# Scores of cached index keys: quadrant dots, a one-group lag and transposes two groups ahead

## The diff under test

The dots of one sample and one of the two stacked keys are now a matmul of 64 rows (the key's half of the partitions) by 64 columns. Four of them, one for each quadrant of the array, replace two 128x128 matmuls with half-zero weights; `QB` shrinks to 64 columns a sample and isn't cleared any more. A dots bank now holds one key parity of both samples, the samples in its two partition halves. The head sums take 128 rows and 64 columns each, parity 0 in one column half and parity 1 in the other, and run one group behind the dots. The transposes run two groups ahead. The relus' results and the dots' banks are double (`RL`, `DOTS`). The loops over groups are written out on TensorE, ScalarE and VectorE; the copies of scores come one group after they were.

```diff
-        RL = [at(kg2 + b * 512, 512) for b in range(2)]
+        RL = [[at(kg2 + r * 512, 512), at(kg2 + 2112 + r * 512, 512)] for r in range(2)]
+        DOTS = [[BK[2], BK[5]], [BK[3], BK[6]]]
...
-                def scores(j, final):
-                    for g in range(4):
-                        for hh in range(2):
-                            pe.wait_ge(s_kte[hh], j * 4 + (g + 1))
-                        for bb in range(2):
-                            pe.wait_ge(s_rle[bb], j * 4 + g)
-                            last = pe.matmul(BK[2 + bb], QB[:, 2 * g + bb, :],
-                                             KT[g % 2][:, :, bb * N_PAGES:(bb + 1) * N_PAGES], start=True, stop=True)
-                            last.then_inc(s_dotp[bb], 1)
-                        if g < 3:
-                            transpose_keys(j, g + 1)
-                        elif not final:
-                            transpose_keys(j + 1, 0)
-                        for bb in range(2):
-                            pe.wait_ge(s_rle[bb], j * 4 + (g + 1))
-                            ...
-                            last = pe.matmul(BK[4], CM[:, 2 * g + bb, :], RL[bb], start=(g == bb == 0), stop=(g == 3 and bb == 1))
-                            last.then_inc(s_cmb[bb], 1)
+                def key_dots(n):
+                    for hh in range(2):
+                        pe.wait_ge(s_kte[hh], n + 1)
+                    for par in range(2):
+                        if n >= 2:
+                            pe.wait_ge(s_rle[par], n - 1)
+                    for bb in range(2):
+                        for par in range(2):
+                            rows = slice(par * DI, par * DI + DI)
+                            to = (bb ^ par) * NS
+                            last = pe.matmul(DOTS[par][n % 2][to:to + NS, :], QB[rows, 2 * (n % 4) + bb, :],
+                                             KT[n % 2][rows, :, bb * N_PAGES:(bb + 1) * N_PAGES], start=True, stop=True)
+                            if bb:
+                                last.then_inc(s_dotp[par], 1)
+
+                def combine_heads(n):
+                    ...
+                    for par in range(2):
+                        pe.wait_ge(s_rle[par], n + 1)
+                        last = pe.matmul(BK[4][par * NS:par * NS + NS, :], CM[:, par, n % 4, :], RL[par][n % 2],
+                                         start=(n % 4 == 0), stop=(n % 4 == 3))
+                        last.then_inc(s_cmb[par], 1)
...
+                transpose_keys(1)
                 pe.wait_ge(s_qb, 1)
-                with pe.Fori(0, 7) as j:
-                    scores(j, False)
-                scores(7, True)
+                for n in range(N_KEYS):
+                    key_dots(n)
+                    if n:
+                        combine_heads(n - 1)
+                    if n + 2 < N_KEYS:
+                        transpose_keys(n + 2)
+                combine_heads(N_KEYS - 1)
...
-                own(dve.memset(QB, 0.0))
...
-                for b in range(DEC_B):
-                    last = dve.tensor_scalar(CM[:, b, :], CM[:, b, :], WCOL[:, b:b + 1], None, ALU.mult)
+                for par in range(2):
+                    for half in range(2):
+                        rows = slice(half * NS, half * NS + NS)
+                        factor = WCOL[rows, :].rearrange("p (g b) -> p g b", b=2)[:, :, half ^ par:(half ^ par) + 1]
+                        last = dve.tensor_tensor(CM[rows, par], CM[rows, par], factor.to_broadcast([NS, 4, NS]), ALU.mult)
...
-                with dve.Fori(0, 7) as j:
-                    for g in range(1, 4):
-                        keys_out(j, g)
-                    keys_out(j + 1, 0)
-                    scores_out(j)
-                ...
+                for n in range(1, N_KEYS):
+                    keys_out(n)
+                    if n % 4 == 1 and n > 4:
+                        scores_out(n // 4 - 1)
                 scores_out(7)
```

More of the change, by code:

```diff
@@ L117, in shape_constants @@
     r = np.arange(P)
-    col = np.arange(DEC_B * P)
-    cb, cpar, cb2, ct = col // P, (col % P) // NS, (col % NS) // DEC_T, col % DEC_T
-    comb = ((r[:, None] // NS == cpar) & (r[:, None] % DEC_T == ct) & (cb == cb2)).astype(np.float32)
+    col = np.arange(DEC_B * NS)
+    cpar, cg, cb2, ct = col // (4 * NS), col // NS % 4, (col % NS) // DEC_T, col % DEC_T
+    comb = ((r[:, None] % DEC_T == ct) & (cb2 == 2 * cg + (r[:, None] // NS ^ cpar))).astype(np.float32)
     onehot = np.zeros((N_BUCKETS, REV), np.float32)
@@ L262, in program @@
         SC = at(z, SCW)
-        QB = at(z + SCW, 1024).rearrange("p (b n) -> p b n", n=P)
-        CM = at(z + SCW + 1024, 1024).rearrange("p (b n) -> p b n", n=P)
+        QB = at(z + SCW, 512).rearrange("p (b n) -> p b n", n=NS)
+        CM = at(z + SCW + 512, 512).rearrange("p (r g n) -> p r g n", r=2, n=NS)
         CV = [at(z + b * SEQ, SEQ) for b in range(4)]
         Q2 = VST[0]
-        KT = [at(z + SCW + 2048 + b * 1024, 1024).rearrange("p (o n) -> p o n", n=P) for b in range(2)]
+        KT = [at(z + SCW + 1024 + b * 1024, 1024).rearrange("p (o n) -> p o n", n=P) for b in range(2)]
         assert SCW + 4096 <= KD * T
@@ L368, in program @@
         U0 = (3, 3)
+        N_KEYS = 32
         class Own:
@@ L420, in _ @@
                 sp.wait_ge(s_full[1], 3)
-                sp.dma_start(CM, a["COMB"]).then_inc(s_cmd, 16)
+                sp.dma_start(CM.rearrange("p r g n -> p (r g n)"), a["COMB"]).then_inc(s_cmd, 16)
                 sp.wait_ge(s_free[1], 3)
@@ L607, in _, with transpose_keys @@
                 last.then_inc(s_sm, 1)
-                def transpose_keys(j, g):
-                    pe.wait_ge(s_pg[g], j * 16 + 16)
+                def transpose_keys(n):
+                    pe.wait_ge(s_pg[n % 4], n // 4 * 16 + 16)
                     for hh in range(2):
-                        pe.wait_ge(s_kte[hh], j * 4 + g)
+                        if n:
+                            pe.wait_ge(s_kte[hh], n)
                         for q in range(4):
-                            last = pe.transpose(BK[hh][:, q * P:(q + 1) * P], PG[g][:, 4 * hh + q, :], ident)
+                            last = pe.transpose(BK[hh][:, q * P:(q + 1) * P], PG[n % 4][:, 4 * hh + q, :], ident)
@@ L615, in transpose_keys @@
                         last.then_inc(s_ktp, 1)
-                def scores(j, final):
-                    for g in range(4):
-                        for hh in range(2):
-                            pe.wait_ge(s_kte[hh], j * 4 + (g + 1))
-                        for bb in range(2):
-                            pe.wait_ge(s_rle[bb], j * 4 + g)
-                            last = pe.matmul(BK[2 + bb], QB[:, 2 * g + bb, :],
-                                             KT[g % 2][:, :, bb * N_PAGES:(bb + 1) * N_PAGES], start=True, stop=True)
-                            last.then_inc(s_dotp[bb], 1)
-                        if g < 3:
-                            transpose_keys(j, g + 1)
-                        elif not final:
-                            transpose_keys(j + 1, 0)
-                        for bb in range(2):
-                            pe.wait_ge(s_rle[bb], j * 4 + (g + 1))
-                            if g == bb == 0:
-                                pe.wait_ge(s_cm, 1)
-                                pe.wait_ge(s_sce, j)
-                            last = pe.matmul(BK[4], CM[:, 2 * g + bb, :], RL[bb], start=(g == bb == 0), stop=(g == 3 and bb == 1))
-                            last.then_inc(s_cmb[bb], 1)
@@ new lines, in combine_heads @@
+                def combine_heads(n):
+                    if n == 0:
+                        pe.wait_ge(s_cm, 1)
+                    if n % 4 == 0 and n:
+                        pe.wait_ge(s_sce, n // 4)
+                    for par in range(2):
[3 more added lines that the diff above has]
+                        last.then_inc(s_cmb[par], 1)
@@ L638, in _ @@
                 pe.wait_ge(s_free[1], uses[1])
-                transpose_keys(0, 0)
+                transpose_keys(0)
                 pe.wait_ge(s_wl, 1)
                 pe.matmul(BK[7][:, 0:DEC_B], WLT[0:NS, :], C("BEQ", NS, DEC_B), start=True, stop=True).then_inc(s_wcolp, 1)
+                transpose_keys(1)
                 pe.wait_ge(s_qb, 1)
-                with pe.Fori(0, 7) as j:
-                    scores(j, False)
-                scores(7, True)
+                for n in range(N_KEYS):
+                    key_dots(n)
+                    if n:
+                        combine_heads(n - 1)
+                    if n + 2 < N_KEYS:
+                        transpose_keys(n + 2)
@@ L785, in _ @@
                 act.activation(smw[:, NT + 1, :], BK[6][:, (NT + 1) * 16:(NT + 2) * 16], ACT.Copy).then_inc(s_smc, 1)
[L787 to L792, removed]
+                for n in range(N_KEYS):
+                    for par in range(2):
+                        if n >= 2:
+                            act.wait_ge(s_cmb[par], n - 1)
```

(35 more changed lines are left out.)

## The program it belongs to

```python
D_IDX, H_IDX, PAST_LEN, PAGE_SIZE = 64, 8, 8192, 128
k_idx_past = cache_idx_k[layer, page_table].reshape(b, past, D_IDX)
dots  = jnp.einsum('bthd,bsd->bths', q_idx, k_idx_keys) * (D_IDX ** -0.5)
score = jnp.einsum('bths,bth->bts', jax.nn.relu(dots), w_idx)
_, idx = lax.top_k(score, 256)          # then softmax attention over the gathered keys
```

## The kernel as it stood

| what | value |
|---|---|
| median of the runs | 2608.48 us |
| the profiled execution's span | 2640.8 us (the profiled execution has no time of its own beside it) |
| first to last matmul of the cached-key dots (L623) | 101.4 to 238.1 us |
| TensorE busy, 119 to 136, 136 to 153, ... 221 to 238 us | 17.00 of 17.00 us in each |
| VectorE busy there, of 17 us | 5.61 to 5.85 us |
| ScalarE busy there, of 17 us | 4.54 to 4.78 us |
| relu on ScalarE (L792), 128x512 | 64 times, mean 598 ns |
| granted TensorE clock there | 1.00 |
| DMA there | share 0.40 to 0.43, 116 to 123 GB/s |
| TensorE busy over the whole span | 2442.9 us (93%) |

### Its profile

How to read it: one execution, slowest core, us unless ns; L and a number is a source line. 1 busy time by engine, 2 the same in 40 slices (tenths; PEclk the granted TensorE clock), 3 DMA queues, 4 the chain that set the end, 5 groups by cost and what they waited for, 6 DMA issues and landing times. The chain is left out here.

```text
span 2640.8 us, 38151 instructions
## 1 busy us (share of the span) xinstructions
PE 2442.9 (93%) x14807; PEld 1946.7 (74%) x14807; DVE 1691.1 (64%) x2934; ACT 912.7 (35%) x1419; POOL 604.4 (23%) x675
## 2 busy tenths in 40 slices
PE   8999999999999995888888787999999999999996
PEld 4555566665466654777665567999999999999996
DVE  4335999999998876666345454536656665654444
ACT  2124644455514642333322232213121121134443
POOL 0120000020015673444426651110000000022221
PEclk9999999999999996988858888999999999999998
DMA  4341011222136785000336554411112211262011
GB/s 194 100 119 48 9 74 74 74 87 89 66 130 212 264 262 194 18 0 0 121 110 213 160 143 148 154 47 63 57 65 73 73 57 65 79 221 78 25 41 68
DMA packets 74461, 269.13 MB, mean 102 GB/s; under 512 B 12016, under 2 KB 18672, under 8 KB 70256
## 3 DMA queue, kind: packets, MB, share of 16 engines
q1 hardware_dynamic: 43920, 168.79, 17.6%
q0 software_dynamic: 28448, 96.93, 11.7%
q10 hardware_dynamic: 1984, 1.98, 0.2%
HBM read 211.96 MB, written 55.70 MB: 101 GB/s over the span
## 5 line engine op out<-in xcount | busy, mean ns | idle before, releaser
L2453 PE MATMUL psum<-feed_forward_parts 128*128 128x272 f32 x5760 | 725.0, 288 | 20.2 <-POOL feed_forward_parts L2416 14.1
L2453 PEld LDWEIGHTS psum<-feed_forward_parts 128*128 128x128 f32 x5760 | 724.3, 189 | 20.6 <-POOL feed_forward_parts L2416 14.3
L563 PE MATMUL psum<-base,rest 128*128 128x364 f32 (+1 forms) x1152 | 353.8, 469 | 4.0 <-ACT rest L801 4.0
L563 PEld LDWEIGHTS psum<-base,rest 128*128 128x128 f32 x1152 | 218.4, 190 | 139.7 <-issue 6.2
L2528 PE MATMUL psum<-feed_forward_parts 128*128 128x272 f32 x2112 | 271.7, 290 | 8.0 <-DVE base L2796 6.9
L2528 PEld LDWEIGHTS psum<-feed_forward_parts 128*128 128x128 f32 x2112 | 267.7, 188 | 11.8 <-DVE base L2796 4.4
L715 PE MATMUL psum<-base,rest 128*128 128x364 f32 (+1 forms) x768 | 236.5, 467 | 0.0
L875 ACT ACTIVATE rest<-rest 128x384 bf16<-128x384 f32 (+2 forms) x192 | 184.3, 962 | 147.2 <-DVE rest L1097 136.0
L715 PEld LDWEIGHTS psum<-base,rest 128*128 128x128 f32 x768 | 144.9, 189 | 91.2 <-issue 4.2
L394 POOL DMA_INDIRECT rest<-in_CK,rest x128 | 137.0, 1070 | 125.7 <-DVE rest L1222 45.9
L2729 DVE TENSOR_TENSOR feed_forward<-psum,base 128x816 f32<-128x816 f32 x44 | 44.4, 1008 | 172.1 <-PE psum L2453 172.1
(11 more groups left out here) (428 smaller groups left out, 3515.9 us busy)
## 6 DMA issues: line engine op xcount, KB each, us to landing
rest<-in_WG SPq DMA_DIRECT2D x11, 2048.0 KB, 8.7
feed_forward<-in_WUP SPq DMA_DIRECT2D x44, 512.0 KB
tmp_PR<-rest SPq DMA_DIRECT2D x40, 544.0 KB
tmp_H<-base POOLq DMA_DIRECT2D x22, 544.0 KB, 5.4
feed_forward<-in_WDN SPq DMA_DIRECT2D x8, 1408.0 KB
feed_forward<-tmp_PR SPq DMA_DIRECT2D x16, 544.0 KB, 4.5
feed_forward_parts<-tmp_H SPq DMA_DIRECT2D x16, 544.0 KB
rest<-tmp_PR SPq DMA_DIRECT2D x16, 512.0 KB, 4.1
```

The source lines that it names most:

```text
L563: last = pe.matmul(PP[b][:, c0:c0 + n], weights(k), rhs(k)[:, t0:t0 + n], start=(k == 0), stop=(k == K - 1))
L2453: last = pe.matmul(PB[m][:, c0:c0 + TG], weights(wp), inputs(ip)[:, t0:t0 + TG], start=(k == 0 and n == 0), stop=(k == K - 1 and n == 2))
```

## Expected

TensorE was taken to bound the cached-key stage: cutting its 32 groups from 4.31 to 2.6 us saves 55 us, less 4 us for drains, start and late fetches, so about 51 us and 2557 us, range 2546 to 2583 us.

## Measured

Faster: a run takes 1.6% less time than it did.

The changed kernel takes 2568.24 us, median of four runs (2563.11 to 2570.75), against 2607.23 us for the kernel before, measured beside it: ratio 0.9842, 95% interval [0.9828, 0.9855], 39 us less. The prediction was 2557 us with a range of 2546 to 2583.

The account below looks back on a forecast made before the run.

Parts of the forecast that it names:

- TensorE bounds the stage of the cached-key scores: Cached-key scores: TensorE takes 4.31 us a group without a gap; 32 groups fill the 137 us.
- The quadrants run together, eight passes in 0.86 us, and the column halves too, four passes in 0.86: Dots and head sums: array parts work side by side, so each falls from 1.72 to 0.86 us a group.
- The transposes stay at 0.87 us; drains between shapes, the start and late fetches cost 4 us in all: Cached-key stage: transposes keep 0.87 us a group; 4 us comes off the 55 us saving for drains, start and late fetches.
- VectorE, ScalarE and the fetches do not take over: Cached-key stage at 2.6 us a group: VectorE and ScalarE have about a turn of slack; fetches have 10.4 us, needing 4.3.
- The saving reaches the end: After the cached-key stage: every engine's following work starts after it, so the saving should reach the kernel's end.
- The rival of quadrants one after the other: Dots and head sums: small matmuls run serially, 6.03 us a group, 2663 us; chance of a slower kernel 0.04.
- row halves that don't overlap: Dots: they stay at 1.72 us, a group takes 3.45 us, about 2581 us; no separate chance given.

## Review

### Why the prediction held its range and missed by 11 us

The main cause of the measured 39 us is that the four quadrants, and the two column halves, of TensorE work at the same time: the dots of a group of 512 KB of cached keys fell from 1.72 to 1.02 us and the head sums from 1.72 to 1.01, in a stage in which TensorE had no idle time before or after. With full 128x128 matmuls put back and the rest of the change left in, the kernel took 2609.29 us against 2609.11 for the kernel before.

- **TensorE bounds the stage of the cached-key scores, 4.31 us for each of its 32 groups.** Right. It was busy for all of each 17 us stretch, and the changed kernel still is.
- **The quadrants run together, eight passes in 0.86 us, and the column halves too, four passes in 0.86.** Right. Repeating the head sums on the same tiles added 0.86 us a group. The dots were not repeated, but their passes started four at a time, at 152.09 and 152.57 us, and the next block at 153.11; so a round of four took 0.48 and 0.54 us with what the change of shape adds, and 0.43 us is one full pass. The kernel before had shown the columns' part in its small projection (48 passes of 364 columns, on four groups of columns, in 3.85 us), and its prompt scores hinted at it for row halves (12 passes of 384 columns took 2.96 us, between 3.84 one after the other and 1.92 two at a time).
- **The transposes stay at 0.87 us; drains between shapes, the start and late fetches cost 4 us in all.** This is the term that failed. Every change of tile shape in the changed kernel costs about 0.15 us, there are three in a group, and 3 x 0.15 x 32 = 14 us. It made a group 3.05 us instead of 2.6, and the gain 40 us instead of 55. Three runs carry it: without any change of shape the same blocks were 1.72, 1.72 and 0.87 us apart; with a fourth change and no more work a group took 3.20 us; with more work and no more changes it took 0.86 us more and not 1.01. A fourth run shows that the size depends on the shapes: with full-width head sums behind quadrant dots, the two changes that were left cost 0.15 and 0.20 us. The Trainium skill, TensorEngine Tiling (Array Packing), section Key Properties, says that changing the tiling mode, and not merely the tile, drains TensorE. The traces agree in that every change of shape in this stage cost time, 0.10 us at the end of a block and 0.05 at the start of the next, and that passes which went to the other column half of the same shape cost none, 0.43 us for a round.
- **VectorE, ScalarE and the fetches do not take over.** Right, with the change's order. They had 8.3 and 6.5 of 17 us at most, and a fetch of a group's keys landed in 4.4 us, as before (4.3). With the blocks in the order of before (the head sums behind the transposes of the next group) and the same tiles, the second head sum waited for its relu and a group took 3.34 us; the kernel then took 2579.17 us. So 9 to 11 us of the gain need the head sums one group behind and the transposes two ahead. The prediction counted that slack as given and didn't price it.
- **The saving reaches the end.** Right. The next stage started 40.3 us earlier, and the median fell by 39.0.
- **The rival of quadrants one after the other, 2663 us**, is refuted by the dots' 1.02 us, and so is that of row halves that don't overlap, 2581 us with 1.72 us of dots. The time alone would not have told: 2568.24 lies about as near to 2581 as to 2557. That it fell within 2546 to 2583 us is in part luck, as no rival had priced the changes of shape; only 4 us in all stood for them, the start and late fetches.

The cost could have been suspected from the trace of the kernel before. Within its stage, with one shape throughout, the first weight load of the dots and of the transposes started 0.43 us before its block, under the last pass of the block before, and that of the head sums 0.11 us before, under the last transpose. Where the small projection (L598, 128x16 tiles) followed the index projections (L563, 128x128), no load ran ahead (columns: start, length, engine, line, operation):

```profile
89.74 0.47 PE L563 MATMUL psum<-rest 128*128 128x360 f32 x1
...
90.13 0.13 PEld L598 LDWEIGHTS psum<-base,rest 128*16 128x16 f32 x8 [0.51 <-issue]
```

The last pass of 360 columns began at 89.74 us and the first of the new shape at 90.13, 0.39 us later, where the pass before it (from 89.43) took 0.31: 0.08 us at the end of the old shape, though the code also waits for other engines there. In this stage of the changed kernel no load ran ahead across a change of shape either.

Whether the 0.15 us is the emptying of the array alone or in part the weight load that can't run ahead is not separated. The experiment with full-width head sums suggests that the load has a share in the part at a block's start. There the second load began 0.10 us after the first, and the start cost 0.10 us; at the start of the dots, of the head sums and of the transposes of the changed kernel a second round of loads began 0.06 us after the first, and the start cost 0.05 to 0.06. It is not the tile's size that decides, as the transposes load 128x128 tiles too. No run varied the load alone.

### What to carry to other kernels

Where a stage is bound by float32 matmuls with zeros in their weights, cutting them into 64x64 or 128x64 tiles that run together halves the time of their passes (here 1.72 to 0.86 us, 1.02 with the switch), if their partitions and banks fit. Charge 0.15 to 0.2 us for each switch between tile shapes, to unchanged matmuls beside them as well. A fourth switch in a group cost what the others did, so grouping the work such that shapes change less often should pay; no run here tried it. When a block on TensorE gets shorter, look at once which other engine's result it used to cover: here an order that was free before had become worth 9 to 11 us.

### What the runs showed of the hardware

- Four float32 matmuls of 64x64 weights and 512 columns, one on each quadrant, took 1.02 us with their switch (two passes each, four at a time), against 1.72 us for two of 128x128. Without a switch, two on 128x64 halves took 0.86 us.
- A change of tile shape cost about 0.15 us: 3.05 us for a group with three, 3.20 with four, and none of it with one shape. Not expected was where it falls: mostly at the end of the old shape's block, so that an unchanged block, the transposes, seems to have grown from 0.87 to 1.02 us.
- At a switch the old block lost 0.10 to 0.11 us at its end, whether it was of 64x64, 128x64 or 128x128 tiles. The new one lost 0.10 us at its start for full-width matmul weights behind 64x64 tiles, and 0.05 to 0.06 for the small tiles and for the 128x128 transposes.
- A first weight load ran up to 0.43 us ahead of its block where the shape stayed, and not at all at the changes of shape looked at here.
- The page and the time can part: the profiled execution of the kernel before was 32 us over its median, nearly all of it far behind the stage that was changed.
